# Down products of the experts as three rounded products, with the down weights loaded an expert ahead and split on the chip

### What does this kernel compute?

```python
def swiglu(x, w_gate, w_up, w_down):
    return (jax.nn.silu(x @ w_gate) * (x @ w_up)) @ w_down
...
    def run(args):
        xs, rw, e = args
        return swiglu(xs, w_gate[e], w_up[e], w_down[e]) * rw[:, None].astype(xs.dtype)
...
    routed = routed_experts(t, idx, wts, w_gate, w_up, w_down)
    shared = swiglu(t, w_sh_gate, w_sh_up, w_sh_down)
    return (routed + shared).reshape(shp)
```

### What was edited?

The down weights get two raw buffers, and a rounded part (`d_high`) and the rest (`d_low`). When expert e begins, ScalarE rounds its down weights in two pieces and VectorE subtracts, before both go on to the gate and up weights of expert e+1. The hidden rows are kept as a rounded part and a rest, and the down product is three rounded products per slice. The load of the down weights is issued when the split of the expert before has read its raw buffer, no longer when the down product two blocks back is done.

```diff
-        down = sb("down_w", [P, 2 * WD])
+        down = [sb(f"down_raw{u}", [P, WD]) for u in range(2)]
+        d_high, d_low = sb("down_high", [P, 2 * WD], F32R), sb("down_low", [P, 2 * WD], F32R)
...
-        hT = sb("hiddenT", [P, F // P, P])
+        h_high, h_low = sb("hidden_highT", [P, F // P, P], F32R), sb("hidden_lowT", [P, F // P, P], F32R)
...
+        DP = F // P
...
-            def next_d(e, u, first):
-
-                held(sp, downed, first * 2 + 2 * SH, g.passed)
+            def next_d(e, u):
+
+                held(sp, d_split, e * DP, g.passed)
                 load_d(1 - u, of(g.w_down, e))
...
             def project(n, at):
 
-                held(pe, h_kept, n + 1, g.passed)
+                held(pe, h_split, n + 1, g.passed)
...
                     for k in range(F // P):
-                        mm = nc.tensor.matmul(y_ps[half][:], hT[:, k, :], down[:, w(half, k)], start=(k == 0),
+                        nc.tensor.matmul(y_ps[half][:], h_high[:, k, :], d_high[:, w(half, k)], start=(k == 0), stop=False)
+                        nc.tensor.matmul(y_ps[half][:], h_high[:, k, :], d_low[:, w(half, k)], start=False, stop=False)
+                        mm = nc.tensor.matmul(y_ps[half][:], h_low[:, k, :], d_high[:, w(half, k)], start=False,
                                               stop=(k == F // P - 1))
...
-                    held(pe, d_in[u], own * 16 + (i * 16 + 16), g.passed)
+                    held(pe, d_split, own * DP + (i * (2 * DP) + (2 - u) * DP), g.passed)
...
+            def cast_d(u, loads):
+                act.wait_ge(d_in[u], loads * 16)
+                for k in range(DP):
+                    nc.scalar.copy(d_high[:, u * WD + k * D:u * WD + (k + 1) * D], down[u][:, k * D:(k + 1) * D]
+                                   ).then_inc(d_cast, 1)
+
...
                 if not isinstance(e, int) or e:
                     held(act, gated, first + SH, g.passed)
+                if not isinstance(e, int) or e:
+
+                    held(act, downed, first * 2 + (2 * SH - 2), g.passed)
+                    cast_d(u, i + (2 - u))
                 if not last:
                     cast_gu(1 - u, 1 if isinstance(e, int) and e == 0 else i + 2)
...
-                nc.scalar.copy(hT[:], h_ps[:, 0:F].rearrange("p (k t) -> p k t", k=F // P)).then_inc(h_kept, 1)
+                nc.scalar.copy(h_high[:], h_ps[:, 0:F].rearrange("p (k t) -> p k t", k=F // P)).then_inc(h_kept, 1)
...
+            def split_d(e, u):
+                for k in range(DP):
+                    dve.wait_ge(d_cast, e * DP + (k + 1))
+                    at = slice(u * WD + k * D, u * WD + (k + 1) * D)
+                    nc.vector.tensor_tensor(d_low[:, at], down[u][:, k * D:(k + 1) * D], d_high[:, at], ALU.subtract
+                                            ).then_inc(d_split, 1)
...
             def begin(e, u, i, first, last):
+                if not isinstance(e, int) or e:
+                    split_d(e, u)
                 if not last:
                     split_gu(e + 1, 1 - u)
...
                 turned(n + 1)
                 if not isinstance(n, int) or n:
                     keep_y(n - 1, m)
+                dve.wait_ge(h_kept, n + 1)
+                nc.vector.tensor_tensor(h_low[:], h_ps[:, 0:F].rearrange("p (k t) -> p k t", k=F // P), h_high[:],
+                                        ALU.subtract).then_inc(h_split, 1)
```

More of the change, by code:

```diff
@@ L1614, in experts @@
         (token_ready, scattered, index_ready, index_made, now_ready, to_ready, x_arr, x_turned, xt_high, xt_low, gu_in0, gu_in1,
-         d_in0, d_in1, gu_cast, gu_split, gated, silu_ready, h_ready, h_turned, h_kept, downed, y_act, y_dve,
+         d_in0, d_in1, gu_cast, gu_split, d_cast, d_split, gated, silu_ready, h_ready, h_turned, h_kept, h_split, downed, y_act, y_dve,
          y_out, y_added0, y_added1) = sems(
@@ L1618, in experts @@
             "xt_high", "xt_low", "gu_in0", "gu_in1", "d_in0", "d_in1", "gu_cast", "gu_split",
-            "gated", "silu_ready", "h_ready", "h_turned", "h_kept", "downed", "y_act", "y_dve", "y_out", "y_added0",
+            "d_cast", "d_split", "gated", "silu_ready", "h_ready", "h_turned", "h_kept", "h_split", "downed", "y_act", "y_dve", "y_out", "y_added0",
             "y_added1")
@@ L1665, in load_d @@
             def load_d(u, w):
-                sp.dma_start(down[:, u * WD:(u + 1) * WD].rearrange("p (k f) -> p k f", f=D),
+                sp.dma_start(down[u][:].rearrange("p (k f) -> p k f", f=D),
                              w.rearrange("(k p) f -> p k f", p=P)).then_inc(d_in[u], 16)
-            sp.sem_inc(d_in[1], 16)
             of = lambda w, e: w[0][ds(e, 1)].rearrange("a r c -> (a r) c")
@@ L1704, in pair @@
                 for u in (1, 0):
-                    _, (first,) = nc.values_load_multi_w_load_instructions(
-                        g.bounds[0:1, ds(i * 2 + (1 - u), 1)], (sp.engine,), min_val=0, max_val=MOST)
                     if gu_left or u:
-                        next_d(i * 2 + (2 - u), u, first)
+                        next_d(i * 2 + (2 - u), u)
                     if gu_left - 1 + u > 0:
@@ L1843, in begin @@
                 if isinstance(e, int) and e == 0:
-                    pe.wait_ge(d_in[0], 16)
-                else:
-                    held(pe, d_in[1 - u], (i + (1 if u else 2)) * 16, g.passed)
+                    pe.wait_ge(d_split, DP)
             turn(0)
             blocks(pe, body, begin)
-            pe.wait_ge(d_in[0], (E // 2 + 1) * 16)
+            pe.wait_ge(d_split, (E + 1) * DP)
             project(last_block(pe) + (SH - 1), 0)
@@ L1885, in body @@
                 act.wait_ge(h_turned, n + 1)
-                nc.scalar.copy(hT[:], h_ps[:, 0:F].rearrange("p (k t) -> p k t", k=F // P)).then_inc(h_kept, 1)
+                nc.scalar.copy(h_high[:], h_ps[:, 0:F].rearrange("p (k t) -> p k t", k=F // P)).then_inc(h_kept, 1)
             cast_gu(0, 1)
             turned(0)
+            cast_d(0, 1)
             blocks(act, body, begin)
@@ L1966, in _ @@
             turned(0)
+            split_d(0, 0)
             blocks(dve, body, begin)
```

### Where does the old version spend its time?

The page is one execution under the profiler, slowest core; times in us unless marked ns, Lnnn a source line. Parts: engine busy times, 40 slices in busy tenths (PEclk is TensorE's granted clock), DMA queues, the critical chain, the costliest instruction groups (busy, mean ns, idle before and its releaser), DMA issues. The chain is left out here.

```text
span 4206.8 us, 67735 instructions
## 1 busy us (share of the span) xinstructions
PE 3690.5 (88%) x21000; PEld 2518.2 (60%) x21001; DVE 2153.5 (51%) x4082; ACT 1617.4 (38%) x3323; POOL 1345.6 (32%) x1087
## 2 busy tenths in 40 slices
PE   7999995888879988969965879999999999999991
PEld 4444443666646656647853556667676666667660
DVE  1700995777755545536873235544444443443446
ACT  1011111666644434436631134433333433333433
POOL 0112210000033333323324744444444444444444
PEclk9999997999989989989977989999999999999996
DMA  3003335333089999983315469987888977787886
GB/s 112 20 24 146 138 97 125 71 80 68 2 322 408 409 381 374 401 351 107 106 53 176 137 207 253 275 238 196 218 225 227 268 170 192 190 209 176 230 203 192
DMA packets 362907, 818.10 MB, mean 194 GB/s; under 512 B 32665, under 2 KB 212121, under 8 KB 327383
## 3 DMA queue, kind: packets, MB, share of 16 engines
q0 software_dynamic: 121760, 487.71, 38.3%
q1 hardware_dynamic: 240958, 327.91, 24.8%
HBM read 659.79 MB, written 156.10 MB: 194 GB/s over the span
## 5 line engine op out<-in xcount | busy, mean ns | idle before, releaser
L1750 POOL DMA_INDIRECT y_s<-y_rows,scatter_now x322 | 546.4, 1697 | 414.2 <-DVE scatter_now L1938 231.4
L1815 PE MATMUL y_ps<-down_w,hiddenT 128*128 (+1 forms) x1416 | 639.9, 595 | 1.3 <-DVE y_rows L1939 1.3
L1824 PE MATMUL gate_up_ps<-gu_high,x_highT 128*128 128x512 f32 x1416 | 573.7, 405 | 31.6 <-DVE x_lowT L1914 21.5
L198 PE MATMUL p_bank<-xT,wcol 128*128 128x512 f32 (+1 forms) x1600 | 595.5, 532 | 2.6 <-ACT rows L300 1.1
L1826 PE MATMUL gate_up_ps<-gu_high,x_lowT 128*128 128x512 f32 x1416 | 557.5, 394 | 0.0
L1825 PE MATMUL gate_up_ps<-gu_low,x_highT 128*128 128x512 f32 x1416 | 555.8, 392 | 0.0
L198 PEld LDWEIGHTS p_bank<-xT,wcol 128*128 128x128 f32 x1600 | 280.1, 192 | 301.0 <-issue 298.1
L1815 PEld LDWEIGHTS y_ps<-down_w,hiddenT 128*128 128x128 f32 x1416 | 256.0, 191 | 257.8 <-issue 257.5
L1742 POOL DMA_INDIRECT x_rows<-x_s,gather_now x179 | 179.7, 1004 | 583.5 <-DVE gather_now L1908 525.0
L1920 DVE TENSOR_TENSOR gu_low<-gu_raw,gu_high 128x1024 fp32r<-128x1024 f32 x260 | 301.1, 1221 | 110.7 <-ACT gu_high L1863 105.4
L1948 DVE TENSOR_TENSOR hidden<-silu_gate,gate_up_ps 128x256 f32<-128x256 f32 x177 | 74.3, 420 | 515.3 <-ACT silu_gate L1881 515.3
(11 more groups left out here) (280 smaller groups left out, 5737.0 us busy)
## 6 DMA issues: line engine op xcount, KB each, us to landing
gu_raw<-in_w_gate_dram SPq DMA_DIRECT2D x64, 1024.0 KB, 11.7
gu_raw<-in_w_up_dram SPq DMA_DIRECT2D x64, 1024.0 KB, 15.4
down_w<-in_w_down_dram SPq DMA_DIRECT2D x64, 1024.0 KB, 6.7
wcol<-in_w_in_dram SPq DMA_DIRECT2D x20, 512.0 KB, 4.0
x_s<-x SPq DMA_DIRECT2D x17, 512.0 KB, 3.0
x_own_rows<-x_s SPq DMA_DIRECT2D x17, 512.0 KB, 3.9
out_dram<-rows POOLq DMA_DIRECT2D x8, 1024.0 KB, 7.7
x_res<-in_x_prompt_dram SPq DMA_DIRECT2D x16, 512.0 KB, 4.9
```

The lines of the kernel that those rows point to most:

```text
L198: mm = nc.tensor.matmul(bank[c][:, 0:n], wcol[u][:, k, :], xT[:, k, s:s + n], start=(k == 0), stop=(k == KT - 1))
L1750: pool.indirect_dma_start(out=g.y[half], out_offset=bass.IndirectOffsetOnAxis(ap=to[half][:], axis=0), in_=y[half][:], in_offset=None, com ...
L1815: mm = nc.tensor.matmul(y_ps[half][:], hT[:, k, :], down[:, w(half, k)], start=(k == 0), stop=(k == F // P - 1))
L1824: nc.tensor.matmul(out, x_high[:, k, :], both(gu_high, k), start=(k == 0), stop=False)
```

### How long did it take before?

| | |
|---|---|
| median of 3 runs | 4208.65 us (4205.72 to 4213.99) |
| span of the profiled execution | 4206.8 us |
| TensorE (PE) busy | 3690.5 us, 88% |
| VectorE (DVE) busy | 2153.5 us, 51% |
| ScalarE (ACT) busy | 1617.4 us, 38% |
| GpSimd (POOL) busy | 1345.6 us, 32% |
| mean granted TensorE clock | 0.947 |
| moved by DMA | 818.10 MB |

### What was predicted before the run?

TensorE was taken to set the pace in the expert stage; +1.5 us an expert and about +0.3 for scatter waits made 1.8 x 64 = +115 us, so 4320 us, 8 in 10 between 4225 and 4400 us.

### Faster or slower?

New time over old: 1.0199, so slower.

The changed kernel takes 4295.27 us (median, 4285.75 to 4298.13) against 4208.15 us for the kernel before: a ratio of 1.0199, 95% interval 1.0184 to 1.0213. It is 2.0% slower, some 87 us (4208.15 us is of four runs of the kernel before, the 4208.65 us of its table of three). The span of its profiled execution is 4294.6 us.

What follows compares the result with a forecast made beforehand.

Steps and rivals of the forecast that it cites:

- The gain of TensorE: Down product in each routed block: twelve rounded products, 2.73 us, replace 3.60 us; TensorE saves about 0.7 us a block.
- The first block of an expert: Block after an expert begins: 2.3 us more VectorE subtractions ahead of the gate/up split; grows from 10.0 to about 11.7 us.
- The second block: Block following an expert's first: index picked late, gather over 7 us, loses about 1.4 us: 10.7 us.
- The sum: Routed experts: +1.5 us each, about +0.3 for scatter waits, 1.8 x 64 = +115 us.
- VectorE's waits for the scatter: Routed experts: about +0.3 us an expert where VectorE also waits for a scatter.
- my 1.5 without that term: Routed experts: +1.5 us each, from 22.4 against some 20.5 us with two blocks, 31.7 against 30.6 with three.
- The other side: VectorE's split hides behind the blocks, TensorE keeps most of 0.7 us x 160 blocks: about 4120 us; faster by over 0.2%: 0.12.

### Why was the prediction right?

The forecast was 4320 us with a range of 4225 to 4400 and 0.83 for slower; measured were 4295.27 us, 2.0% more than before.

- **The main cause.** When an expert begins, VectorE and ScalarE now round and split its down weights ahead of the gate/up weights of the next one, and only then serve the running block. That makes TensorE wait: 102 us between 2650 and 4000 us for the hidden rows, the low part of x and the gather, against 11 us before. The same casts and subtractions run at the end of the expert's first block took 4196.74 us in place of 4295.27; left out altogether they gave 4200.01 us. It is where they stand that costs, not their amount. The load of down starts later too when the split is moved, but that is not the reason: cut to 16 of 1024 columns in the changed kernel, it left the time at 4298.62 us. A smaller part comes from the loads of gate and up, which now start at the same moment as the gather: cut to an eighth they give 4260.59 us. Over the whole routed stage TensorE was idle for 28.5 us before and 148.8 us after.
- **The gain of TensorE.** I said 0.7 us a block, from 0.228 us a rounded product and 3.60 us for the old one. A free block went from 10.01 to 9.33 us. By the Trainium skill, "FP8 and Floating Point Precision", section TensorE Precision Notes, a true float32 product makes four passes through the array; by that rule, as an estimate, three in place of four would save a quarter of the down product, 0.86 of 3.44 us. The trace shows less: the 3.44 us became 12 x 0.229 = 2.75 us, 2.83 us up to the next turning, a fifth at most. In the kernel as a whole only 60 us of 108 were seen, as 4355.05 us with the full-precision product and all else kept against 4295.27 us; the wait for the hidden rows, 13.0 us between 2650 and 4000 us with the full-precision product, is 35.3 us with the rounded ones.
- **The first block of an expert.** I counted 2.3 us of subtractions ahead of the gate/up split and a block of 11.7 us. Measured: a mean of 11.67 and a median of 11.49 us. The pick of the gather index came 2.1 us later (10.09 against 8.00 us after the gate/up start).
- **The second block.** I said 10.7 us, from one gather that let TensorE stand for 1.43 us. Measured: 11.27 us. The step was right and its size too small: the gathers that TensorE waited for took 7.85 us, since the loads of gate, up and down start within 1.3 us of the pick (before the change those of gate and up started 3.0 us behind it, and the waited-for gathers took 7.26 us). With gate and up loads cut to an eighth they took 7.32 us, and with the down load later as well at most 6.04 us. The Trainium skill, "DMA: Bandwidth & Descriptors", section Queues, rings and completion order, has each DMA engine serve its queue rows in turn, packet by packet; the slower gather beside large loads fits that, but no run here looks into an engine.
- **The sum.** I added 0.3 us an expert for VectorE's waits for the scatter, and that term failed: ScalarE's wait for them fell from 144.0 to 11.6 us between 2650 and 4000 us and VectorE's from 121.8 to 5.5. Why is open. Longer blocks, which would leave the scatters more time, are not the whole of it: with the split moved behind the first block the kernel is faster than the one before, and the waits are still 11.5 and 22.5 us. What the routed stage really lost is 86.3 us / 62 experts = 1.4 us each, where I had 1.8; my 1.5 without that term would have given 4305 us (4208.65 + 1.5 x 64). The forecast also came out near because two misses offset each other: the second block was sized too small, but 16 of the 62 experts have only one block, and I charged the second block's wait to all.
- **The clock, which I left out.** In 23 of the 157 gate/up products after the change the run of 24 matmuls took more than 5.8 us instead of 5.3, 37 us too much in all; before it was 3 products and 6 us. With the late split it is back at 3 products and 5 us, although TensorE waits 64.8 us for gathers there, so this part, some 30 us, came with the waits for VectorE. The count leaves out the down products. How much of the 99 us it makes by itself was not tried.
- **The other side.** I gave 4120 us for the case that the split hides behind the blocks and TensorE keeps most of its 0.7 us a block. With the split moved it does hide, and the kernel still takes 4196.74 us, since the gather then ends last. Only with the late split and the gate/up loads cut to an eighth did it come to 4140.72 us.

### What carries over to other kernels?

Work that is due once per group should be placed behind the steps that another engine waits for soonest; before adding it at the head, follow what is issued behind it, above all an index that a gather needs, because its delay reaches the bottleneck a block later. A shorter step on the bottleneck is worth only as much as the next chain has slack: here 60 us of 108 beside the early split, and 16 us net once the split was moved. Large loads that start together with an urgent gather slow it: here 7.85 us beside them and at most 6.04 us without. Starting them a few microseconds later should help, and the kernel before, where they came 3.0 us behind the pick and the gather took 7.26 us, points that way; in the changed kernel it was not tried.

### What did the runs show of the hardware that I had not expected?

TensorE's clock can fall after pauses of less than a microsecond. From TensorE's timeline of the kernel after, another start of an expert:

```profile
3227.70 0.39 PE L1816 MATMUL y_ps<-down_high,hidden_lowT 128*128 x1
3228.96 0.44 PE L1838 MATMUL hid_ps<-ident,hidden 128*128 128x128 f32 x2 [0.87 <-DVE hidden L1967]
3230.22 0.50 PE L1825 MATMUL gate_up_ps<-gu_high,x_highT 128*128 128x512 f32 x1 [0.82 <-DVE x_lowT L1924]
...
3231.28 0.63 PE L1825 MATMUL gate_up_ps<-gu_high,x_highT 128*128 128x512 f32 x1
3231.71 0.63 PE L1826 MATMUL gate_up_ps<-gu_low,x_highT 128*128 128x512 f32 x1
...
3234.20 0.39 PE L1826 MATMUL gate_up_ps<-gu_low,x_highT 128*128 128x512 f32 x1
3234.43 0.40 PE L1827 MATMUL gate_up_ps<-gu_high,x_lowT 128*128 128x512 f32 x1
```

Two pauses of 0.87 and 0.82 us stand before the product, and from about 3230.9 to 3234 us its matmuls follow each other every 0.43 us in place of 0.23. The windows of the same kernel show the granted clock there (us, then the busy time of PE, PEld, DVE, ACT and POOL, the granted clock, the DMA share and GB/s):

```profile
3231.00:3235.00 4.00, 4.00 (x13) 3.15 (x12) 0.27 (x1) 0.00 (x0) 3.13 (x2) 0.61 1.07 365
3235.00:3238.00 3.00, 2.83 (x14) 2.03 (x13) 0.00 (x0) 0.38 (x1) 0.00 (x0) 1.00 1.05 307
```

The mean of 0.61 over four microseconds is that of a stretch at the lower level, 1.2 GHz, and a piece at 2.4 GHz. The Trainium skill, "TensorE: Matmul & The Clock Gate", section "Wait — 56ns, not 53.3ns?", gives 426.7 ns from start to start for 512 columns at the lower level and 215.7 ns at the upper; the 0.43 us agree, and the upper level shows 0.228 us in this kernel, 6% more. The two pauses of 1.22 and 0.82 us at 3206 and 3207 us were not followed by a slower clock, so a given pause may or may not cost it.

Nor had I expected that the waits for the scatters, 144.0 and 121.8 us before, would nearly vanish in a kernel that is only 2% slower. The views of waits, 2650 to 4000 us, before and after:

```profile
ACT y_rows L1869 <- DMA y_s<-y_rows,scatter_now: 144.0, 53, 4.1
...
DVE scatter_now L1938 <- DMA y_s<-y_rows,scatter_now: 121.8, 72, 3.1
```

```profile
ACT y_rows L1874 <- DMA y_s<-y_rows,scatter_now: 11.6, 8, 1.7
...
DVE scatter_now L1955 <- DMA y_s<-y_rows,scatter_now: 5.5, 10, 0.9
```
